# Differential attention of a two-layer hybrid step, rewritten as 72 rounds with transposes two rounds late

## The chip, the cores and the metric

The program runs on one core of a Trainium2 chip. The metric is device time in microseconds (us), from launch to the last output. A time with a decimal point below is a time of this kernel unless another unit is named. Engines are called as the profile calls them: PE (TensorE matmuls) with PEld (its weight loads), DVE (VectorE), ACT (ScalarE), POOL (GpSimd), SP (SyncE, which here issues transfers).

## What is computed

A two-layer denoising step: layer 0 has differential attention, layer 1 grouped-query attention, each followed by a convolutional feed-forward network. The change touches layer 0's attention alone. Cut to that part, for the 1024 sample tokens (which also see 128 cached keys) and the 128 prompt tokens:

```python
def diff_qkv(h, w_qkv, rope):                      # 8 heads, 2 x 64 columns each
    q, k, v = jnp.split(h @ w_qkv, 3, axis=-1)
    ...
    q, k = rot(q), rot(k)                          # rotary embedding, sample only
    return q, k, v

def block(qb):                                     # one block of 128 queries, one head
    p1 = softmax(q1 @ k1.T * scale)
    p2 = softmax(q2 @ k2.T * scale)
    a = p1 - lam * p2
    return a @ v
...
o = rms_norm(o, subln_w) * (1.0 - lam_init)
x = x + g_a * (o @ w_o)
```

Everything is in float32. Beside the tokens' own work, this phase also computes the adaptive-norm parameters of later layers (`silu(cond) @ mod_w`), in 40 slices that are spread over it.

## The kernel before

`phase_diff_attention` (L1297 to L1849) holds the whole phase. Each engine has its own program, written out in Python, and engines meet only in semaphores. There are 1152 tokens: eight tiles of 128 sample queries (each against 1152 keys, in three banks of 384 columns for each of the two softmaxes) and a ninth tile, the prompt, against its own 128 keys.

A head has ten **steps** (`STEPS`), 0 to 9; steps 1 to 8 compute the scores of tiles 1 to 8. On PE the body is `slices, scores(s), rest of step_uses(h, s)`:

- **M** (L1647): four matmuls of one slice of `mod_w`, in steps 1, 3, 4, 5, 7, 8. DVE adds the result to `acc` (L1800, L1806). ACT issues the load of the next slice (`load_slice`, L1369) once M is done. After each eighth M there is **MT** (L1657), four transposes.
- **scores** (SC, L1713): 18 matmuls into banks 0 to 5. They wait until both exponentials of the tile before are done (`exp`). DVE then takes the two row maxima (L1769) and ACT the two exponentials (L1501) into `e0` (two buffers) and `e1` (one). DVE's `combine` (L1775 to L1778) makes `e0` the difference of the two softmaxes.
- **T** (L1292): nine transposes of the tile *before*, in groups of three columns blocks, each copied by ACT to `pt` (L1486).
- **W** (L206 to L208): one of the nine projection parts (q, k, v, three parts of 384 columns) of the *next* head, 24 matmuls over `wh` and `wl`. ACT copies it out.
- **PV** (L1687): for every second tile, nine matmuls of `pt` with the values; ACT squares and copies the result (L1509, L1486).
- **ST** (L1693) sums the squares, DVE adds (L1783), POOL takes the root (L1595); **BC** (L1698) spreads it over the partitions, DVE multiplies (L1790), POOL splits and stores (L300 to L306).
- **vt** (L1665): nine transposes of the values, all in step 0, ahead of the scores of tile 1. **ck**, **ko** (L1668, L1671): the cached keys and the prompt's keys.

All of these but the scores use two PSUM banks, 6 and 7, **in strict turns** (`Ring`): a use waits until the last use of its bank has been read out, in the order of `step_uses`. That includes ST (two columns wide) and BC. In step 9, the border between heads, PE does T of tile 8, the scores of the next head's tile 0, PV, ST, a further part of projection (`W+`, k of the head after next), BC.

ACT does in a step: the copies of T, then `next_slice`, the exponentials, the copies of W and PV. `w_hi` (L1481) rounds a weight block, which POOL's `w_lo` (L1589) subtracts. The last head has no W and no M. Behind it PE does four blocks of the output projection ahead (`out_bank_ahead`), three of them at the very end.

## Time and profile before

| | us |
|---|---|
| median of three runs | 3524.15 |
| lowest, highest | 3523.22, 3524.66 |
| the profiled execution, launch to end | 3526.85 |
| its span, first to last instruction | 3525.1 |
| differential attention in it, first scores to the phase's last matmul | 110.96 to 909.8 |

The profile is one execution. Of PE the rows give the modelled time of matmuls, which overlap: a duration of one row is longer than its distance from the next. So distances between starts are used to tell what a group costs, and "idle before" what the engine stood still for in front of a row. PEld rows tell the same of the weight loads. The clock column is the granted PE clock as a share of full speed: 1.00 is 2.4 GHz, 0.50 is 1.2 GHz.

### The profile page before, as it was taken

The numbers are of one execution on the slowest core, as the hardware profiler recorded it, in microseconds if no ns is written. First come the engines' busy times: TensorE is split into PE (matmuls) and PEld (weight loads), VectorE is DVE, ScalarE is ACT, GpSimd is POOL, SyncE is SP. The second block draws the span as 40 slices with busy tenths as digits, with TensorE's granted clock in tenths as the row PEclk, the third lists the DMA queues.
The fourth block names the chain that finished last, engine by engine and source line by source line (L and its number), as shares of the span: only waits on it lengthen the run. The fifth ranks groups of instructions, "written<-read, shape, count | busy, mean of one in ns | idle before, by whom it ended". The sixth has DMA issues, their size and how long they took to land. (4 is left out here: it accounts for less than half of the span.)

```text
span 3525.1 us, 51658 instructions
## 1 busy us (share of the span) xinstructions
PE 3310.3 (94%) x20797; PEld 3053.4 (87%) x20797; DVE 1886.6 (54%) x2696; ACT 1185.1 (34%) x2113; POOL 945.4 (27%) x730
## 2 busy tenths in 40 slices
PE   5999999997989999999998999998898999999997
PEld 4777877776989999999988877776798999999997
DVE  4555665655165554554555566665326454555455
ACT  3344444444132212122223556665423111222122
POOL 1122221222333322233334122222143222333221
PEclk9999999998999999999999999999899999999999
DMA  6333333323211111111113111101322111111101
GB/s 243 102 99 107 103 108 99 106 80 130 84 42 42 54 42 42 36 42 36 54 30 87 40 33 28 35 24 35 111 92 65 37 42 36 42 42 53 36 30 60
DMA packets 206659, 229.78 MB, mean 65 GB/s; under 512 B 30564, under 2 KB 173533, under 8 KB 205341
## 3 DMA queue, kind: packets, MB, share of 16 engines
q1 hardware_dynamic: 186973, 162.69, 15.3%
q10 hardware_dynamic: 11664, 42.47, 3.6%
q0 software_dynamic: 7856, 22.29, 1.8%
q8 instruction: 118, 1.93, 0.2%
q14 instruction: 48, 0.39, 0.0%
HBM read 181.79 MB, written 31.98 MB: 61 GB/s over the span
## 5 line engine op out<-in xcount | busy, mean ns | idle before, releaser
L206 PE MATMUL psum<-Hh,wh 128*128 128x384 f32 x3360 | 1141.3, 340 | 36.8 <-ACT Hh L414 16.3
L208 PE MATMUL psum<-Hl,wh 128*128 128x384 f32 x3360 | 1129.3, 336 | 0.0
L207 PE MATMUL psum<-Hh,wl 128*128 128x384 f32 x3360 | 1128.6, 336 | 0.0
L313 DVE SCALAR_TENSOR_TENSOR x<-psum,mod,x 128x384 f32<-128x384 f32 (+2 forms) x768 | 376.8, 514 | 648.5 <-PE psum L208 603.7
L206 PEld LDWEIGHTS psum<-Hh,wh 128*128 128x128 f32 x3360 | 635.4, 189 | 48.0 <-issue 18.6
L207 PEld LDWEIGHTS psum<-Hh,wl 128*128 128x128 f32 x3360 | 635.2, 189 | 0.0
L208 PEld LDWEIGHTS psum<-Hl,wh 128*128 128x128 f32 x3360 | 634.6, 189 | 0.0
L888 POOL TENSOR_TENSOR wl<-wr,wh 128x1024 fp32r<-128x1024 f32 x88 | 219.6, 2495 | 988.2 <-ACT wh L778 988.2
L838 ACT ACTIVATE ff_u<-psum 128x768 f32<-128x768 f32 x86 | 70.0, 814 | 1092.1 <-PE psum L208 1092.1
L1050 DVE SCALAR_TENSOR_TENSOR ff_c<-ff_u,par,ff_c 128x1153 f32<-128x1153 f32 x172 | 371.5, 2160 | 15.6 <-DVE ff_c L1047 5.2
L206 PE MATMUL psum<-ff_ah,ff_dh 128*128 128x384 f32 x1056 | 364.9, 346 | 13.1 <-DVE x L313 8.3
L208 PE MATMUL psum<-ff_al,ff_dh 128*128 128x384 f32 x1056 | 357.3, 338 | 0.0
L207 PE MATMUL psum<-ff_ah,ff_dl 128*128 128x384 f32 x1056 | 357.0, 338 | 0.0
L2476 DVE TENSOR_REDUCE ga_nm<-psum 128x1 f32<-128x1152 f32 x144 | 177.9, 1235 | 104.4 <-PE psum L2343 104.4
L206 PEld LDWEIGHTS psum<-ff_ah,ff_dh 128*128 128x128 f32 x1056 | 199.5, 189 | 31.3 <-DVE x L313 16.1
L1047 DVE TENSOR_SCALAR ff_c<-ff_u,par 128x1153 f32<-128x1153 f32 x86 | 80.1, 932 | 273.6 <-ACT ff_u L840 273.6
L1769 DVE TENSOR_REDUCE da_nb<-psum 128x1 f32<-128x1152 f32 x144 | 171.6, 1233 | 60.8 <-PE psum L1713 60.7
L2356 PE MATMUL psum<-ident,ga_e 128*128 128x128 f32 x1168 | 170.5, 287 | 32.9 <-ACT ga_e L2180 31.3
L207 PEld LDWEIGHTS psum<-ff_ah,ff_dl 128*128 128x128 f32 x1056 | 200.2, 190 | 0.0
L208 PEld LDWEIGHTS psum<-ff_al,ff_dh 128*128 128x128 f32 x1056 | 200.0, 189 | 0.0
L2356 PEld LDWEIGHTS psum<-ident,ga_e 128*128 128x128 f32 x1168 | 130.7, 145 | 77.5 <-ACT ga_e L2180 51.5
L2180 ACT ACTIVATE ga_e<-psum,ga_nm,ga_r 128x1152 f32<-128x1152 f32 x144 | 174.9, 1216 | 48.4 <-DVE ga_nm L2480 45.0
(229 smaller groups left out, 4257.5 us busy)
## 6 DMA issues: line engine op xcount, KB each, us to landing
wr<-w_up SPq DMA_DIRECT2D x88, 512.0 KB, 3.8
ff_dr<-w_down SPq DMA_DIRECT2D x22, 1024.0 KB, 6.0
da_mw<-mod_w ACTq DMA_DIRECT2D x40, 512.0 KB, 3.9
wr<-mod_w ACTq DMA_DIRECT2D x40, 512.0 KB, 4.8
wr<-w_qkv_diff SPq DMA_DIRECT2D x24, 512.0 KB, 19.2
x<-x_save SPq DMA_DIRECT2D x16, 576.0 KB, 6.7
in_mw<-mod_w SPq DMA_DIRECT2D x8, 1024.0 KB, 10.6
Hh<-oh_save SPq DMA_DIRECT2D x14, 576.0 KB, 9.7
```

Source lines behind the costliest of these rows:

```text
L206: pe.matmul(out, w_hi, m_hi, start=start, stop=False)
L207: pe.matmul(out, w_lo, m_hi, start=False, stop=False)
L208: return pe.matmul(out, w_hi, m_lo, start=False, stop=stop)
L313: last = dve.scalar_tensor_tensor(g.x[:, m, lo:hi], g.PS[:, bank, lo - n * NB:hi - n * NB], g.mod[:, gate + m, cond:cond + 1], g.x[:, m, l ...
L838: act.activation(u[:, 1:1 + 2 * NB].rearrange("p (n t) -> p n t", n=2), PS[:, s:s + 2, 0:NB], ACT.Copy)
L888: pool.tensor_tensor(g.wl[:, j % 2, :, :], g.wr[:, j % 2, :, :], g.wh[:, j % 2, :, :].bitcast(F32), ALU.subtract).then_inc(b.w_lo, 1)
L1047: dve.tensor_scalar(c, u[:, 0:PADT], tap(0), bias, ALU.mult, ALU.add).then_inc(b.conv, 1)
L1050: dve.scalar_tensor_tensor(c, u[:, step:step + PADT], tap(step), c, ALU.mult, ALU.add).then_inc(b.conv, 1)
L1769: dve.reduce_max(b.nb[:, m:m + 1], banks(g, m, t), AX.XY if t < QT else AX.X, negate=True).then_inc(b.nmax, 1)
L2180: act.activation(like_banks(b.e[:, m, :], t), banks(g, m, t), ACT.Exp, bias=b.nm[:, 1, m:m + 1], scale=b.r[:, j % 2, t, m:m + 1], accum_ou ...
L2356: last = pe.transpose(out[:, c, :], b.e[:, m, (c0 + c) * P:(c0 + c + 1) * P], g.ident[:, :])
L2476: dve.reduce_max(b.nm[:, 0, m:m + 1], banks(g, m, t), AX.XY if t < QT else AX.X, negate=True).then_inc(b.mx, 1)
```

## The change

Heads no longer have borders. The eight heads of nine tiles become 72 **rounds**; in round r PE computes the scores of tile r, and handles the transposes of tile **r - 2** (before: r - 1). Two further rounds at the end empty the pipe.

- A tile's nine transposes go in as four ahead of the scores (`in_front`), four behind them, and the ninth into columns 384 to 511 of the bank that the projection part of the round uses (`rider`). ACT copies it right behind the projection's copy. ACT's exponentials wait for it (`transposed`), since they overwrite `e0`. Where there is no projection (last head) the ninth is a use of its own.
- ST, BC, ck and ko leave the two banks in turns: they write columns 384 and up of the score banks (`spot`), ahead of the scores, after the exponentials of the round before. DVE reads ST's ahead of the first maximum and BC's between the two maxima.
- M moves from ahead of the scores to behind W, in rounds 3 to 8 of a head; `accumulate` moves to the end of DVE's round.
- PV waits for its copies in three pieces (chunks 0, 4, 8), and falls in rounds 3, 5, 7 of a head and 0, 1 of the next.
- vt moves to rounds 1 and 2, behind W. `W+` is gone: each of the nine rounds has one part, k's first in round 0.
- At the end the four blocks of `out_bank_ahead` stand between the last T, PV, ST and BC.

```diff
-class Ring:
-    def wait_free(self, eng, free, name):
-        n = self.before + self.names[name]
-        if self.head is not None or n >= 2:
-            eng.wait_ge(free[WORK + n % 2], self.earlier(name))
...
+class Turns:
+        for use in uses:
+            self.order[use] = len(self.order)
+            if use[0] in own:
+                continue
+            place, turns = "AB"[turns % 2], turns + 1
+            self.place[use], self.prior[use] = place, count.get(place, 0)
...
-    SLOTS = [(h, s) for h in range(HEADS - 1) for s in (1, 3, 4, 5, 7, 8)]
+    SLOTS = [(h, s) for h in range(HEADS - 1) for s in (3, 4, 5, 6, 7, 8)]
...
+    def in_front(r):
+        uses, tile = [], turned_tile(r)
+        if tile:
+            uses.append(("T",) + tile + (0,))
+        uses += means(r) + spreads(r)
+        if r < ROUNDS and at(r)[0] < LAST:
+            uses += {2: [("ck", at(r)[0] + 1)], 3: [("ko", at(r)[0] + 1)]}.get(at(r)[1], [])
+        return uses
+
+    def behind(r):
+        uses, tile = [], turned_tile(r)
+        if tile and tile[1] < QT:
+            uses.append(("T",) + tile + (1,))
+            if rider(r) is None:
+                uses.append(("T",) + tile + (2,))
+        if r >= ROUNDS:
+            return uses + weighted(r)
+        h, s = at(r)
+        if h < LAST:
+            uses.append(project_use(r))
+        uses += slice_uses(h, s) + weighted(r)
+        return uses + {1: [("vt", h, 0)], 2: [("vt", h, 1), ("vt", h, 2)]}.get(s, [])
...
+    def spot(use):
+        if use[0] == "ST":
+            return PS[:, 0, NB:NB + 2]
+        if use[0] == "BC":
+            n = PAIRS[use[2]][1]
+            if use[1] == LAST and use[2] >= 2:
+                return PS[:, 3, 0:n * P].rearrange("p (c q) -> p c q", c=n)
+            return PS[:, 3:3 + n, NB:NB + P]
+        return PS[:, {"ck": 5, "ko": 4}[use[0]], NB:NB + P]
...
+            def project(use, tile):
...
                 ring.wait_free(pe, free, use)
+                if tile is not None:
+                    transposes(g, pe, PS[:, bank, NB:NB + P], b.e0[:, (TILES * tile[0] + tile[1]) % 2, :], 8, 1).then_inc(b.turned, 1)
+                linear_bank(g, pe, bank, g.wh[:, slot(h, x)], g.wl[:, slot(h, x)], n).then_inc(b.full, 1)
...
+            def softmax(r):
+                t = at(r)[1]
+                if r >= 2:
+                    transposed(act, r - 2)
...
+            for r in range(ROUNDS):
+                for use in in_front(r):
+                    if use[0] == "T":
+                        do(use, r)
+                scores_free(r)
+                for use in in_front(r):
+                    if use[0] != "T":
+                        do(use, r)
+                scores(r)
+                for use in behind(r):
+                    do(use, r)
+            pe.wait_ge(b.exp, 2 * ROUNDS)
+            for r in (ROUNDS, ROUNDS + 1):
+                for use in in_front(r) + behind(r):
+                    do(use, r)
+                out_bank_ahead(g, pe, b, r - ROUNDS, Y0)
...
+            for r in range(ROUNDS):
+                h, s = at(r)
+                for use in means(r):
+                    mean_square(use, r)
+                maximum(r, 0)
+                for use in spreads(r):
+                    normalise(use, r)
+                maximum(r, 1)
...
+                combine(r)
+                for use in slice_uses(h, s):
+                    accumulate(use)
```

Two places show the order. First PE, head 0, from the end of one tile's work through the next scores to the next projection. Before (PV, BC, M, scores of tile 6, nine transposes of tile 5, W):

```order
L1687 MATMUL psum<-da_pt,da_v 128x256 x9
L1698 MATMUL psum<-ident,da_r 128x128 x2
L1647 MATMUL psum<-da_mw,sc 32x512 x2
L1647 MATMUL psum<-wr,sc 32x512 x2
L1713 MATMUL psum<-da_nkh,da_nqh 128x384 x2
L1713 MATMUL psum<-da_nkh,da_nql 128x384 x2
...
L1713 MATMUL psum<-da_nkl,da_nqh 128x384 x2
L1292 MATMUL psum<-ident,da_e 128x128 x9
L206 MATMUL psum<-Hh,wh 128x384
```

Changed (M now the last part of its round; then T, BC, the scores of tile 7, T, W):

```order
L1702 MATMUL psum<-da_mw,sc 32x512 x2
L1702 MATMUL psum<-wr,sc 32x512 x2
L1278 MATMUL psum<-ident,da_e 128x128 x4
L1762 MATMUL psum<-ident,da_r 128x128 x2
L1789 MATMUL psum<-da_nkh,da_nqh 128x384 x2
L1789 MATMUL psum<-da_nkh,da_nql 128x384 x2
...
L1789 MATMUL psum<-da_nkl,da_nqh 128x384 x2
L1278 MATMUL psum<-ident,da_e 128x128 x5
L192 MATMUL psum<-Hh,wh 128x384
```

The nine transposes are split four and five around the scores, and nothing but M or PV stands between W and the next four.

Second ACT, head 0, the step whose end rounds the next k weights. Before (`da_pt` is the copy of a transpose group, `da_e` an exponential, `wh` the rounding of the weights):

```order
L1486 ACTIVATE da_pt<-psum 128x3x128 x3
L1373 DMA da_mw<-mod_w 128x1024
L1374 DMA wr<-mod_w 128x1024
L1501 ACTIVATE da_e,da_l<-psum,da_nb 128x1152 x2
L1486 ACTIVATE da_vt<-psum 128x384
L1481 ACTIVATE wh<-wr 128x1024
```

Changed, from the copies of round 7's transposes to those of round 8's:

```order
L1554 ACTIVATE da_pt<-psum 128x4x128 x2
L1582 ACTIVATE da_e,da_l<-psum,da_nb 128x1152 x2
L1538 ACTIVATE da_vt<-psum 128x384
L1541 ACTIVATE da_pt<-psum 128x128
L1591 ACTIVATE da_sq<-psum 128x256
L1592 ACTIVATE da_o<-psum 128x256
L1426 DMA da_mw<-mod_w 128x1024
L1427 DMA wr<-mod_w 128x1024
L1532 ACTIVATE wh<-wr 128x1024
L1554 ACTIVATE da_pt<-psum 128x4x128 x2
```

The slice's load moved from ahead of the exponentials to behind W's and PV's copies, and the rounding of the weights now stands right ahead of the next round's transpose copies.

## Rows read from the trace of the kernel before

**Rows 1.** Windows (stretch, length, busy by engine, clock, DMA): a head; the last head.

```profile
208.00:304.00 96.00, 89.66 (x595) 75.48 (x594) 58.39 (x80) 43.71 (x88) 22.53 (x28) 1.00 0.35 103
784.00:880.00 96.00, 76.89 (x459) 64.69 (x457) 52.72 (x81) 43.94 (x88) 19.80 (x25) 0.84 0.34 119
```

**Rows 2.** Waits of PE, then PEld, 113 to 810: total us, times, longest.

```profile
PE psum L1292 <- ACT da_pt L1486: 12.4, 49, 0.3
...
PE psum L1657 <- ACT da_o L1486: 0.9, 2, 0.5
```
```profile
PEld psum L1292 <- ACT da_pt L1486: 23.9, 49, 0.5
...
PEld psum L1647 <- ACT da_v L1486: 1.1, 6, 0.2
```

**Rows 3.** Timeline of PE, head 1: start, us, line, operation, count, idle before.

```profile
260.15 4.05 PE L1687 MATMUL psum<-da_pt,da_v 128*128 128x256 f32 x18
264.04 0.61 PE L1698 MATMUL psum<-ident,da_r 128*128 128x128 f32 x4
264.95 0.62 PE L1647 MATMUL psum<-da_mw,sc 128*32 128x512 f32 x2 [0.30 <-ACT da_o L1486]
...
265.94 0.45 PE L1713 MATMUL psum<-da_nkh,da_nqh 64*128 64x384 f32 x2
...
267.74 0.87 PE L1292 MATMUL psum<-ident,da_e 128*128 128x128 f32 x6
268.86 0.55 PE L1292 MATMUL psum<-ident,da_e 128*128 128x128 f32 x3 [0.25 <-ACT da_pt L1486]
269.24 0.44 PE L206 MATMUL psum<-Hh,wh 128*128 128x384 f32 x1
...
273.51 0.50 PE L1693 MATMUL psum<-ones_v,da_sq 128*128 128x1 f32 x4
273.94 0.45 PE L1713 MATMUL psum<-da_nkh,da_nqh 64*128 64x384 f32 x2
```

**Rows 4.** Timeline of PE: first scores of heads 0, 1, 7; last small scores; the next phase.

```profile
110.96 0.44 PE L1713 MATMUL psum<-da_nkh,da_nqh 64*128 64x384 f32 x2 [1.36 <-DVE da_nql L1256]
...
209.28 0.44 PE L1713 MATMUL psum<-da_nkh,da_nqh 64*128 64x384 f32 x2
...
810.65 0.46 PE L1713 MATMUL psum<-da_nkh,da_nqh 64*128 64x384 f32 x2
...
878.16 0.47 PE L1713 MATMUL psum<-da_nkh,da_nqh 64*128 64x128 f32 x2 [2.54 <-ACT da_e L1501]
...
910.76 0.41 PE L206 MATMUL psum<-Hh,wh 128*128 128x384 f32 x1 [0.93 <-PEq L1396]
```

**Rows 5.** Timeline of PE, last head: two steps.

```profile
837.40 0.45 PE L1713 MATMUL psum<-da_nkh,da_nqh 64*128 64x384 f32 x2
...
839.19 0.88 PE L1292 MATMUL psum<-ident,da_e 128*128 128x128 f32 x6
...
843.85 0.69 PE L1713 MATMUL psum<-da_nkh,da_nqh 64*128 64x384 f32 x2 [2.54 <-ACT da_e L1501]
...
847.02 2.38 PE L1292 MATMUL psum<-ident,da_e 128*128 128x128 f32 x9
850.08 4.12 PE L1687 MATMUL psum<-da_pt,da_v 128*128 128x256 f32 x18 [0.67 <-ACT da_pt L1486]
...
854.58 0.45 PE L1713 MATMUL psum<-da_nkh,da_nqh 64*128 64x384 f32 x2
```

**Rows 6.** Groups by line, 113 to 810: shapes, count, busy, mean ns, idle before.

```profile
L1486 ACT ACTIVATE da_pt<-psum 128x384 f32<-128x384 f32 x168 | 76.3, 489 | 146.5 <-PE psum L1292 146.5
L1481 ACT ACTIVATE wh<-wr 128x1024 fp32r<-128x1024 f32 x20 | 21.1, 1054 | 0.0
```
```profile
L1769 DVE TENSOR_REDUCE da_nb<-psum 128x1 f32<-128x1152 f32 x112 | 146.8, 1352 | 50.0 <-PE psum L1713 50.0
L1777 DVE SCALAR_TENSOR_TENSOR da_e<-da_e,da_c 128x1152 f32<-128x1152 f32 x56 | 82.3, 1470 | 2.0
```

**Rows 7.** The tile `wr`, 112 to 880: transfers into it, issue to landing.

```profile
DMA to landing us min/median/max: 4.0/4.8/12.8
```

## What the change will do to the time

> **What bounds the kernel now.** I read in this order: the windows of one head and of the last, the waits of PE and of PEld, PE's timeline of an ordinary step, of the heads' first scores, and of the last head. In a middle head PE is busy 89.66 of 96 us at clock 1.00; in the last only 76.89, at 0.84 [rows 1]. DVE, ACT and POOL have over a third of a head left. So seven heads are bound by PE's own work and by what PE waits for in between, the last by the chain scores, maxima, exponentials, scores.
>
> The starts of the heads give the terms [rows 4]: head 0 takes 209.28 - 110.96 = 98.3 us, heads 1 to 6 take 810.65 - 209.28 = 601.4, or 100.2 each; from the last head's first scores to its small ones 67.5, and from there to the next phase 32.6.
>
> How much of this is waiting? The waits that PEld's records name, 16 kinds in 113 to 810 (first and last shown), add up to 75.6 us; the same of PE, 13 kinds, to 47.0 [rows 2]. They differ since a matmul's modelled end hides part of a stop. An ordinary step decides [rows 3]: six transposes start at 267.74, the next three at 268.86, which is 1.12 us; three take 0.55 and six 0.87, so one more costs 0.107, and six take 0.64. The stop cost 0.48, as PEld has it (23.9 / 49), not 0.25, as PE has it. So I take 75.6 us, 10.8 a head. The Trainium skill, "Perfetto Trace Analysis", section "Identifying the Most-Contended Engine", says that matmul busy time is no good measure since matmuls are pipelined, and sends the reader to the weight loads. By that rule the sum starts from 75.6; by PE's records it would start from 47.0, and this trace sides with the rule. What would follow from 47.0 is a rival below.
>
> **A middle head, worked out new.** What one group costs PE, from start to start without a wait [rows 3]: scores 267.74 - 265.94 = 1.80; W 273.51 - 269.24 = 4.27; PV 264.04 - 260.15 = 3.89; M 265.94 - 264.95 = 0.99; ST 273.94 - 273.51 = 0.43; BC at most its 0.61; three transposes 269.24 - 268.86 = 0.38, so four 0.49 and five 0.60. Where a kind of matmul follows another, the step is in these numbers.
>
> Nothing is removed from PE's work in a middle head, and one thing is added: the transposes are split in two, 0.49 + 0.60 in place of 0.38 + 6 x 0.107 = 1.02. A head is then 9 W, 38.4; eight scores and the small ones (0.5 by the length of three such pairs), 14.9; transposes 8 x 1.09 + 0.2 = 8.9; PV 4 x 3.89 and the small one 0.3, 15.9; ST 1.9; BC 4 x 0.61 + 0.3 = 2.7; nine value transposes at 0.107 with two entries, 1.2; ck and ko 0.3; 40 M in seven heads, 5.7; MT 0.4. Sum **90.3**. That fits: 100.2 - 10.8 = 89.4, plus 8 x 0.07 and a few more seams.
>
> Where the waits go. *Copy of a transpose group*: the three groups shared two banks, so the third waited for the copy of the first. Now each use is a bank of its own that was copied a projection ago. *M behind PV* (0.30 in [rows 3]): M now stands behind W and ahead of PV, and takes the bank of the second group of transposes. *ST, BC, ck, ko*: they no longer take turns. *Border*: vt, T, PV in a row were three uses deep into two banks; now W or M is between them.
>
> What is new and late:
> - Round 8 of a head. ACT does, behind round 7's PV, square and copy (0.7), the issue of two loads (0.8) and the rounding of k's weights, 1.05 [rows 6]; only then the copy of round 8's first four transposes, some 0.6 (three blocks take 0.49 [rows 6]). That is 3.2 us after PV's end. PE comes to the ninth transpose, which is to use that bank, after 0.49 + 0.43 + 0.5 + 0.49, or 1.9. It waits 1.3.
> - DVE's `accumulate` now follows `combine`. The scores' end to both exponentials is 843.85 - 839.19 = 4.66 [rows 5], the combination 1.47 [rows 6] with small ones around it some 2.2, the addition 0.7: 7.6 us after the scores' end. Next round's second transposes want that bank 0.60 + 4.27 + 0.99 + 0.49 + 0.61 + 1.80 = 8.8 after it. The rotary steps of the next head fill DVE's wait for the exponentials (two maxima, 2 x 1.35 [rows 6], leave 1.9 of 4.66) and take the rest of the slack: 0 to 0.5 in rounds 4 and 7.
> - ACT's copy of W is now two copies, 0.8 together; M (0.99) covers it where PV or the next transposes want the bank. 0.1 in nine rounds.
> - The load of a slice is issued behind M or PV, not at the start of a step. It lands in 4.8, at most 12.8 [rows 7], with 0.8 to issue; the next M comes 6.4 to 7.6 after. Nothing at the median; at the worst 7 us, where a load meets that of a weight block. I take 0 to 0.3 a head.
> I take 2.5 us a head for these (bounds 1 and 6): 92.8. **Six heads: 6 x (100.2 - 92.8) = 44.4 less.**
>
> **Head 0.** It lacks the preceding head's tail (two PV 4.2, its transposes 1.3, ST and BC 1.7), and W has left the time ahead of the first scores. Those waited for DVE's rotary chain [rows 4] 1.36 us behind W+; that chain is not touched, so they start at the same time, behind an idle PE of 1.36 + 4.27 = 5.6. Such a stop lowers the clock: in the last head, behind 2.54 idle, scores took 847.02 - 843.85 = 3.17 and nine transposes 3.06 at the lower level before PV ran at the higher [rows 5]. So some 6 us at half speed, 3 more. 92.8 - 7.2 + 3 = 88.6, counted to the next head's first scores: **9.7 less**, bounds 7 and 12.
>
> **The last head.** Nothing fills PE here. A step without PV and one with it took 854.58 - 837.40 = 17.2 us [rows 5]. New: the round without PV is the chain 1.80 + 4.66 plus BC, which stands between exponentials and scores, 0.6: 7.1. In the round with PV, PE does 1.80 + 1.09 + 3.89 + ST 0.43, and PV waits some 0.6 for the copy of its bank (it waited 0.67 [rows 5]): 7.8. At full clock a pair is 14.9. But behind the round without PV PE is idle for 2.5 to 3 us, as before, so scores, transposes and the start of PV run at half clock: 1.4 + 0.6 + 0.7 more, 17.5. Three pairs: 1 more (7 less at full clock). The two rounds ahead of them took 16.5 and take 15, now with the PV of head 6 in them; the end, 32.6, is 17.1 of output blocks, 1.3 of phase change and 14.2 of the rest; there the output blocks now stand in the pauses, and the rest is 11.5. Together **2.5 less** (bounds 11 less, 5 more). The outputs of earlier heads, which the first output block wants, load as before well ahead of it.
>
> **Sum.** 44.4 + 9.7 + 2.5 = 56.6; 3526.85 - 56.6 = 3470.2 for the profiled execution. That one lies 2.7 above the median, so I forecast **3468** against 3524.15.
>
> **Rivals.**
> - *A, the last head keeps the full clock.* PE is idle a little less than before, since four transposes stand in the middle of the pause. Then it gives 11 and not 2.5: 3459. For it: 0.84 in the last head is near the edge; against: 2.54 idle was enough each time.
> - *B, the engines behind the ring are later than I count*: the slice's load meets a weight block, or ACT's queue in rounds 1, 4 and 8. 5 to 6 us a head: 6 x 3 more, 3488.
> - *C, PE's own records are right.* 47.0 to win, 20 us of new waits and seams to pay: 27 less, 3497.
> - *D, slower.* PE runs its queue in order. Four transposes now stand ahead of the scores and wait for a bank, or for `combine`; if that is late, the scores are late, their exponentials too, and with these the next round. The place is DVE's last piece in rounds 3 to 8, the addition of M, with 1.2 us of slack without and nearly none with rotary steps. It decides once it is late by more than 56.6 / 40 = 1.4 us in each of the 40 M rounds; at 2 us the kernel is 3548. Against it: half of these rounds have a PV, 3.9 us more.
> - *E, the rounds don't do what they say*, because each is held by `turned` and not by PE: ACT's exponentials wait for the ninth transpose. It comes 1.1 us after the scores, the first maximum takes 1.35 [rows 6], so this can't decide while the banks are free. The time would be near the old, 3524.
>
> **How the numbers follow.** The forecast 60, A 14, B 14, C 6, D 3, E 3 in 100. The range has to hold 80: forecast, A and B, with their bounds: 6 heads by 1.5 less or by 3.5 more, last head 8 less: **3452 to 3490**. Faster by over 0.2% (7 us, about what a measurement of this kernel can tell from no change) is the forecast with A, B and C: 0.94; within 0.2% E: 0.03; slower D: 0.03.
>
> **What would show it.** Right: middle heads at 92 to 94 us from first scores to first scores; the wait of transposes for `da_pt` and of M for `da_o` gone from PEld's list; the first scores at 111 and at half clock; in round 8 PE waiting a good microsecond for a copy by ACT; the last head's steps in turn 7 and 10. Wrong: a head over 97, with PE's transposes waiting for DVE's `da_acc` (D) or M for a transfer (B); scores in the last head at 1.80 throughout (A). My weakest terms are the 2.5 a head and the clock of the last head.

## The result and the profile after

The changed kernel takes **3491.8 us** (median; 3490.1 to 3493.0) against 3524.4: a ratio of 0.9907, 95% interval 0.9893 to 0.9921. The forecast was 3468, with a range up to 3490. The sign was right, the size was not: 33 us were won and not 56. Measured a second time, again beside the kernel before, it was 3494.8 against 3524.0, ratio 0.9915 (0.9901 to 0.9928).

The profiled execution took 3490.1 us, its span is 3488.3; before these were 3526.85 and 3525.1. Windows first (stretch, length, busy of PE, PEld, DVE, ACT and POOL, clock, DMA), a head and the last head, which answer to [rows 1]. The second window of [rows 1], 784 to 880, is not the last head alone: that head begins at 810.65, so the window holds 26.65 us of head 6, at clock 1.00. The row that compares is shown first; it is of the kernel before:

```profile
810.65:907.73 97.08, 77.97 (x442) 66.45 (x442) 42.37 (x74) 38.88 (x79) 22.29 (x31) 0.81 0.32 116
```

```profile
390.00:486.00 96.00, 92.78 (x620) 79.71 (x619) 58.84 (x82) 44.28 (x88) 24.52 (x29) 1.00 0.38 110
...
772.42:869.50 97.08, 77.60 (x477) 67.51 (x476) 43.88 (x75) 40.06 (x84) 22.49 (x31) 0.91 0.33 116
```

PE is busy 92.78 of 96 us, where it was 89.66. In the last head its busy time is the same (77.60 against 77.97), but the clock is 0.91 and not 0.81. The timeline of PE at the borders, which answers to [rows 4]:

```profile
111.39 0.69 PE L1789 MATMUL psum<-da_nkh,da_nqh 64*128 64x384 f32 x2 [6.58 <-issue]
...
200.69 0.44 PE L1789 MATMUL psum<-da_nkh,da_nqh 64*128 64x384 f32 x2
...
772.42 0.44 PE L1789 MATMUL psum<-da_nkh,da_nqh 64*128 64x384 f32 x2
...
873.89 0.41 PE L192 MATMUL psum<-Hh,wh 128*128 128x384 f32 x1 [4.19 <-PEq L1447]
```

With these starts the whole difference can be laid beside the forecast's terms:

| stretch | before | after | forecast | measured | miss |
|---|---|---|---|---|---|
| up to the first scores | 110.96 | 111.39 | 0 | +0.4 | 0.4 |
| head 0 | 98.3 | 89.3 | -9.7 | -9.0 | 0.7 |
| heads 1 to 6 | 601.4 | 571.7 | -44.4 | -29.6 | 14.8 |
| last head to the next phase | 100.1 | 101.5 | -2.5 | +1.4 | 3.9 |
| behind that | 2614.3 | 2614.4 | 0 | 0 | 0 |

So one of heads 1 to 6 takes 95.3 us where 92.8 was forecast: three quarters of the miss. (The table adds up to 36.8 us, the difference of the two profiled executions; that of the medians is 32.6.) What PE still waits for in 113 to 772 (total us, times, longest), which answers to [rows 2]:

```profile
PE psum L1755 <- ACT da_o L1592: 14.4, 27, 0.8
PE psum L1747 <- DVE mod L447: 4.1, 3, 2.5
PE psum L1278 <- ACT da_pt L1541: 3.6, 7, 0.5
PE psum L1278 <- ACT da_k L1538: 3.1, 7, 0.5
PE psum L1702 <- ACT da_pt L1541: 1.2, 4, 0.3
PE psum L1747 <- ACT da_pt L1541: 0.3, 1, 0.3
```

L1755 is ST, L1747 is PV, L1278 T (and vt, MT), L1702 M; L1789 are the scores, L1762 is BC. The two rows of L1278 are the value transposes (vt) of rounds 1 and 2. The two old stops are gone, as forecast: T for a copy (12.4 us in 49 stops [rows 2]), and M for `da_o`, of which the trace of the kernel before has

```profile
PE psum L1647 <- ACT da_o L1486: 8.4, 19, 0.6
```

No stop of M for a transfer is there. But 27 stops of ST, which stood nowhere in the forecast, make up half of what is left. One such place, head 3, between rounds 3 and 4 on PE (start, us, line, operation, count, idle before):

```profile
431.47 4.15 PE L1747 MATMUL psum<-da_pt,da_v 128*128 128x256 f32 x18
435.46 0.60 PE L1278 MATMUL psum<-ident,da_e 128*128 128x128 f32 x4
436.52 0.58 PE L1755 MATMUL psum<-ones_v,da_sq 128*128 128x1 f32 x4 [0.46 <-ACT da_o L1592]
437.03 0.44 PE L1789 MATMUL psum<-da_nkh,da_nqh 64*128 64x384 f32 x2
```

ST sums squares that ACT makes from PV's result. PV is done with its starts at 435.46; only four transposes stand between it and ST, 1.06 us to the next start instead of 0.49, and ST takes 0.51 instead of 0.43. Before, a whole projection stood there [rows 3].

### The profile page after: what moved, and what is told of

The parts are those of the page before. It is cut to its first block and busy times, and to the rows that moved or that the text cites. A ratio compares the mean times of both kernels' runs of the same rounds, so it can differ in the third digit from the quotient of the medians.

```text
span 3488.3 us, 51766 instructions
## 1 busy us (share of the span) xinstructions
PE 3287.2 (94%) x20797; PEld 3044.4 (87%) x20797; DVE 1875.5 (54%) x2696; ACT 1186.9 (34%) x2113; POOL 951.9 (27%) x730
## 5 line engine op out<-in xcount | busy, mean ns | idle before, releaser
L2254 ACT ACTIVATE ga_e<-psum,ga_nm,ga_r 128x1152 f32<-128x1152 f32 x144 | 175.0, 1217 | 47.9 <-DVE ga_nm L2554 44.4
```

The costliest lines, as they stand in the source:

```text
L2254: act.activation(like_banks(b.e[:, m, :], t), banks(g, m, t), ACT.Exp, bias=b.nm[:, 1, m:m + 1], scale=b.r[:, j % 2, t, m:m + 1], accum_ou ...
```

## The experiments

All edits are to the changed kernel; each was timed beside the kernel before, on the same chip, so the ratios compare, and medians of different rows only to some 3 us, as the first two rows show. The last three columns are of the one profiled execution; "last head on" is the stretch from the last head's first scores to the next phase.

| run | median us (range) | ratio, 95% | head 0 | heads 1 to 6 | last head on |
|---|---|---|---|---|---|
| changed kernel | 3491.8 (3490.1 to 3493.0) | 0.9893 to 0.9921 | 89.3 | 571.7 | 101.5 |
| the same again | 3494.8 (3492.4 to 3495.4) | 0.9901 to 0.9928 | 89.4 | 571.5 | 103.3 |
| ST later | 3476.6 (3474.9 to 3479.7) | 0.9850 to 0.9883 | 87.4 | 557.5 | 105.5 |
| MT's addition first | 3487.2 (3486.7 to 3490.0) | 0.9881 to 0.9914 | 89.3 | 567.5 | 103.2 |
| blocks at the end | 3487.7 (3486.3 to 3488.7) | 0.9882 to 0.9915 | 89.0 | 571.3 | 102.3 |
| no spare columns | 3531.4 (3526.3 to 3537.5) | 1.0013 to 1.0032 | 94.5 | 606.3 | 103.1 |
| DVE 1.2 us later | 3502.4 (3499.4 to 3504.4) | 0.9918 to 0.9951 | 89.5 | 581.1 | 104.5 |
| one more pass at the start | 3489.4 (3488.1 to 3491.1) | 0.9883 to 0.9916 | 87.1 | 573.1 | 102.8 |
| ACT's copies first, last head | 3491.4 (3487.0 to 3492.3) | 0.9890 to 0.9923 | 89.1 | 571.2 | 98.4 |
| all repairs | 3470.8 (3470.1 to 3475.0) | 0.9835 to 0.9868 | 85.9 | 555.4 | 102.8 |
| without the early rounding | 3467.5 (3466.8 to 3470.1) | 0.9828 to 0.9854 | 86.7 | 552.2 | 104.1 |
| POOL's subtraction in round 8 | 3463.9 (3463.0 to 3467.4) | 0.9816 to 0.9843 | 84.4 | 547.8 | 106.1 |
| and pauses filled | 3458.2 (3457.2 to 3465.8) | 0.9804 to 0.9831 | 85.9 | 547.9 | 99.5 |

Where in a head a run wins is seen in the distances from scores to scores on PE, head 3, rounds 0 to 8:

| run | 0 | 1 | 2 | 3 | 4 | 5 | 6 | 7 | 8 | head |
|---|---|---|---|---|---|---|---|---|---|---|
| changed kernel | 12.05 | 8.59 | 8.84 | 13.23 | 8.72 | 13.24 | 8.71 | 13.24 | 7.68 | 94.3 |
| ST later | 11.12 | 8.59 | 9.31 | 12.41 | 8.59 | 12.65 | 8.60 | 12.64 | 8.16 | 92.1 |
| no spare columns | 12.89 | 8.57 | 9.50 | 14.11 | 9.50 | 14.05 | 9.56 | 14.05 | 8.22 | 100.4 |
| DVE 1.2 us later | 12.04 | 8.58 | 8.83 | 13.23 | 8.71 | 13.53 | 8.71 | 13.60 | 7.38 | 94.6 |
| all repairs | 11.12 | 8.60 | 9.31 | 12.41 | 8.59 | 12.65 | 8.60 | 14.22 | 7.35 | 92.9 |
| POOL's subtraction in round 8 | 11.12 | 8.60 | 9.30 | 12.41 | 8.59 | 12.65 | 8.60 | 12.65 | 7.30 | 91.2 |

**ST one round later.**

```diff
     def means(r):
-        return [("ST",) + u[1:] for u in (weighted(r - 1) if r >= 1 else [])]
+        return [("ST",) + u[1:] for u in (weighted(r - 2) if r >= 2 else [])]
     def spreads(r):
-        return [("BC",) + u[1:] for u in (weighted(r - 2) if r >= 2 else [])]
+        return [("BC",) + u[1:] for u in (weighted(r - 3) if r >= 3 else [])]
```

(`ko` moves to another bank's spare columns, and the end of the phase gets the ST that is now left over.)

> Edit: the sums of squares (ST) and their spread (BC) of an output slice each stand one round later; nothing else moves and the same work is done. In the trace of the changed kernel the four transposes and ST in front of the scores take 1.07 + 0.50 us behind a PV round, where they take 0.49 + 0.43 without a wait, and ST is held by ACT's squares and copy. Theory (ST's place behind PV is the first part of the miss): three rounds a head lose 0.65 less and the border round 0.8 less, while round 8 waits 0.6 more behind ACT's rounding of k's weights; 2.1 us a head, so middle heads at 93.2 instead of 95.3, and with 1 to 2 us in the last head 3477 us against 3491.8. Rival 1 (ACT is what is late, not PE's order: the next instruction that wants ACT waits instead, the scores' banks or the transposes' copy): heads stay at 95, 3491. Rival 2 (PE's records overstate the stop because ends of matmuls are modelled): half of it, 3485.

Measured: 3476.6, 15 less, and heads 1 to 6 at 92.9 on the mean. PE at the same kind of place:

```profile
465.72 4.15 PE L1748 MATMUL psum<-da_pt,da_v 128*128 128x256 f32 x18
469.71 0.60 PE L1278 MATMUL psum<-ident,da_e 128*128 128x128 f32 x4
470.14 0.61 PE L1763 MATMUL psum<-ident,da_r 128*128 128x128 f32 x4
470.68 0.33 PE L1790 MATMUL psum<-da_nkh,da_nqh 64*128 64x128 f32 x2
...
472.48 0.33 PE L1278 MATMUL psum<-ident,da_e 128*128 128x128 f32 x1 [0.66 <-ACT da_pt L1554]
```

From PV's next start to the scores it is 0.97 us, which is what the transposes and BC cost by themselves. Both rivals fall: heads did not stay at 95, and the gain is 15 us and not half of that. The last row is the price: in round 8 PE now gets to its fifth transpose before ACT has rounded k's weights and copied the first four. That is the stop that the forecast had at 1.3 us; in the changed kernel PE had already stood still for ACT at ST, so only 0.3 of it was seen.

**MT's addition ahead of the combination.**

```diff
+                for use in slice_uses(h, s):
+                    if use[0] == "MT":
+                        accumulate(use)
                 combine(r)
                 for use in slice_uses(h, s):
-                    accumulate(use)
+                    if use[0] != "MT":
+                        accumulate(use)
```

> Edit: in rounds in which DVE adds the scan's chunk (MT) its addition stands ahead of the combination of the two softmax halves instead of behind it; the same work is done. In the trace of the changed kernel the rounds with MT take 14.95, 16.60, 14.06 and 14.95 us where their like take 13.24. Theory (PV waits for MT's bank because DVE's addition is last in its round): these four rounds fall to 13.3, 7.6 us in all, and one in heads without is unchanged: 3484 us. Rival (the late part is the addition's own operand or DVE's rotary steps ahead of both): the rounds stay at 14 to 16.6, 3491; or the combination is now late and the transposes of the value wait by the 0.5 us of the addition in those rounds, which takes back 2 us, 3486.

Measured: 3487.2. The rounds with MT in heads 1 to 6 went from 14.95, 16.60, 14.06, 14.95 to 14.05, 14.63, 14.05, 14.06, which is 3.8 us and not 7.6. Head 2, round 7, of the changed kernel: DVE, then PE,

```profile
378.82 0.17 DVE L1853 RECIPROCAL da_rl<-da_l 128x1 f32<-128x1 f32 x1
379.02 0.22 DVE L1854 SCALAR_TENSOR_TENSOR da_c<-da_l,da_rl,lam 128x1 f32<-128x1 f32 x1
379.27 1.42 DVE L1855 SCALAR_TENSOR_TENSOR da_e<-da_e,da_c 128x1152 f32<-128x1152 f32 x1
380.61 0.15 DVE L1856 SCALAR_TENSOR_TENSOR da_el<-da_l 128x1 f32<-128x1 f32 x1
380.79 0.26 DVE L447 TENSOR_TENSOR mod<-psum,par 128x16 f32<-128x16 f32 x2
```

```profile
381.10 1.13 PE L1747 MATMUL psum<-da_pt,da_v 128*128 128x256 f32 x4 [2.48 <-DVE mod L447]
```

and of the edited one, where PV waits 0.51 for an addition that stands behind the third rotary step:

```profile
378.06 4.15 PE L1747 MATMUL psum<-da_pt,da_v 128*128 128x256 f32 x18 [0.51 <-DVE mod L447]
```

The mechanism holds, the size was doubled: I had taken 13.24 as the floor, but a round with MT also has MT's own work, which is 0.91 us from start to start (376.65 to 377.56 on PE in the changed kernel, 0.31 of it M's wait for a copy), and that stays. Rounds of 14.05 have no wait for DVE left.

**The blocks at the end.**

```diff
-                out_bank_ahead(g, pe, b, r - ROUNDS, Y0)
+                if r == ROUNDS:
+                    out_bank_ahead(g, pe, b, 0, Y0)
...
-                    out_bank_ahead(g, pe, b, 2, Y0)
+                    out_bank_ahead(g, pe, b, 1, Y0)
...
+            out_bank_ahead(g, pe, b, 2, Y0)
             out_bank_ahead(g, pe, b, 3, Y0).then_inc(b.ahead, 1)
```

> Edit: of the four blocks of the output projection ahead of the phase's end, PE does one (not three) before the last spread (BC) and two (not one) behind it; the same work is done. In the trace of the changed kernel PE's last instruction of the phase is followed by 4.19 us in which PE's sequencer waits, against 0.93 before, and GpSimd's first instruction of the next phase waits 6.9 us behind its last one of this phase. Theory (the end of the phase waits for GpSimd's queue to drain, some 6 us behind its last piece, the root for the last slice, and the output blocks behind the last spread are what hides it): the gap falls from 4.2 to about 1, of which the blocks no longer in the pause give back 0 to 1: phase's end 2 to 3 us earlier, 3489 us. Rival 1 (the gap is a fixed cost of the changed code, such as fetching the next phase's instructions): the gap stays at 4.2 and the time at 3491 to 3492. Rival 2 (the four blocks merely change places: the last slice's chain is the longest, and PE then idles 4 us more ahead of it): gap 1, but the last spread 3 us later, 3491.

The end of the phase in the changed kernel, POOL and then the edited one, POOL and PE:

```profile
866.48 0.46 POOL L288 TENSOR_TENSOR Hl<-da_y,Hh 128x128 fp32r<-128x128 f32 x1
873.85 0.27 POOL L864 MEMSET ff_u<- 128x1 f32 x6 [6.92 <-POOLq L1447]
```

```profile
865.18 0.46 POOL L288 TENSOR_TENSOR Hl<-da_y,Hh 128x128 fp32r<-128x128 f32 x1
...
873.48 0.27 POOL L864 MEMSET ff_u<- 128x1 f32 x6 [7.84 <-POOLq L1447]
```

```profile
873.52 0.41 PE L192 MATMUL psum<-Hh,wh 128*128 128x384 f32 x1 [0.95 <-PEq L1447]
```

PE's gap went from 4.19 to 0.95, so it is no fixed cost of the code. What bounds the phase change is most likely the end of POOL's program: its first instruction of the next phase comes 6.92 us behind its last one in all eight traces in which PE stands still for 4.19. The other engines fit less well. At another phase border of the same trace of the changed kernel (80.28) the next phase starts 0.94 us behind DVE's last operation and 1.78 behind ACT's, where here DVE had been done for 7.28 and ACT for 17.04. But no run moved POOL's last operation alone, so this is inferred and not shown. Before, POOL's own gap was 10.64 us, which PE's output blocks covered, and PE's gap was 0.93 [rows 4]. The stretch from the last small scores to the next phase was 33.1 in the first and 31.9 in the second execution of the changed kernel, and is now 30.8 (842.73 to 873.52): 1.1 to 2.3 us less, not the whole 3.2 by which PE's gap shrank. The median is 4.1 lower than the first and 7.1 lower than the second measurement of the changed kernel, which is more than the traces give.

**The ninth block in a bank of its own again.**

```diff
     def rider(r):
-        return tile if tile and tile[1] < QT and r < ROUNDS and at(r)[0] < LAST else None
+        return None
```

> Edit: the part 'ninth block in the projection's bank' undone: in all rounds the ninth transpose takes a bank of its own behind the five others instead of spare columns of the projection's bank; the same work is done otherwise. This tests the forecast's statement that the spare columns are what makes every use of a bank independent of a copy made in the same round. Theory (spare columns carry the gain): PE waits in each round for ACT's copy of the second group of transposes, 0.4 to 0.5 us, 56 rounds, 25 us more than the changed kernel: 3517. Rival 1 (the order of the rounds carries the gain, since a bank behind the second transposes is wanted only by the projection, 0.6 later): 0 to 5 us more, 3493. Rival 2 (the pool of banks turns one use faster and M and PV collide with DVE's additions too): 50 us more, slower than before, 3540.

Measured: 3531.4, slower than the kernel before. (Its ten times spread over 11 us, and the trace is of the fastest, 3526.3; what the others lose more isn't in it.) Most rounds with a ninth transpose lose 0.8 us, not 0.45. Waits of PE in 113 to 812, and one of the stops, the last row by its weight loads:

```profile
PE psum L192 <- ACT da_pt L1554: 31.8, 55, 0.7
```

```profile
456.63 0.76 PE L1278 MATMUL psum<-ident,da_e 128*128 128x128 f32 x5
457.98 0.44 PE L192 MATMUL psum<-Hh,wh 128*128 128x384 f32 x1 [0.58 <-ACT da_pt L1554]
457.98 0.19 PEld L192 LDWEIGHTS psum<-Hh,wh 128*128 128x128 f32 x1 [0.82 <-ACT da_pt L1554]
```

So the spare columns carry all of the gain in the middle heads: without them heads 1 to 6 take 34.6 us more, when the change had won 29.6, and the new order by itself is 4.9 us slower there than the old one. The rows also show how a stop is to be priced: idle time is given as 0.58, but from T to W it is 1.35 instead of 0.52, so the stop costs **0.83**, and the weight load's row has 0.82 of it: PE's modelled ends hide the rest. That agrees with the rule that the prediction went by, of the Trainium skill ("Perfetto Trace Analysis", section "Identifying the Most-Contended Engine"): matmul busy time is no good measure of TensorE, and the weight loads are to be read instead.

**DVE's last piece 1.2 us later.**

```diff
                 combine(r)
+                if slice_uses(h, s):
+                    dve.reduce_max(b.junk[:, r:r + 1], b.cos[:, 0:1024], AX.X)
                 for use in slice_uses(h, s):
                     accumulate(use)
```

> Edit to the changed kernel: in each of the 41 rounds with a piece of the modulation, DVE does one more reduction over 128x1024 (some 1.2 us, by the reductions over 128x1152 that take 1.36) between the combination and the addition; its result is used by nothing. Work is added, none is left out. It prices the rival in which the accumulation is late. From the trace of the changed kernel: behind a round with PV the addition ends 2.8 us ahead of the next transposes, so nothing is lost; behind a round without PV but with rotary steps it ends 0.9 ahead, so 0.3 to 0.5 is lost in round 4 of seven heads, perhaps in 6 and 8 as well; the four rounds with MT lose 1.2 more each. Theory (the addition has slack in most rounds, the forecast's rival D was far off): 5 to 12 us slower than the changed kernel, 3500. Rival (what is late behind DVE is late in every round, D): 0.7 or more in 40 rounds, 3520 or more. Rival 2 (DVE has slack of microseconds everywhere): 3492.

Measured: 3502.4, 10.6 more, as the theory had it. Rounds 5 and 7, whose transposes want the bank of the round with rotary steps before them, lose 0.29 and 0.36 each, MT rounds 1.1 to 2.9, the others nothing; round 8 gives 0.3 back. Waits of PE in 113 to 783:

```profile
PE psum L1278 <- DVE da_acc L1891: 6.2, 12, 0.9
```

With 1.22 us put in and 0.3 lost, the slack behind a round with rotary steps is 0.9 us. The forecast's rival D had the right place, but 1.2 us more in every one of its rounds cost 9.4 us in six heads, where its 56 would have been needed.

**One more pass at the start.**

```diff
-            for use in FIRST:
+            for use in FIRST[:-1]:
                 do(use, 0)
+            use = FIRST[-1]
+            ring.wait_free(pe, free, use)
+            linear_bank(g, pe, ring.bank(use), g.wh[:, slot(0, "v")], g.wl[:, slot(0, "v")], 2)
+            do(use, 0)
```

> Edit to the changed kernel: PE computes the last value block of head 0 (24 matmuls of the first projection) twice into the same bank, ahead of the first scores, so that it is idle for 1.4 to 2 us there instead of about 6; work is added, its result is the same. In the trace of the changed kernel the first scores start at 111.39 behind 6.58 us of idle PE and take 3.18 us at half clock, where others take 1.79. Theory (the idle stretch lowers the clock, and the start is set by DVE's rotary chain): the first scores start at the same time, take 1.8 us, the next transposes and values run at full clock too, head 0 is 2 to 3 us shorter, 3489 against 3491.8. Rival (the scores would start later, behind the extra pass or its bank): 0 to 3 us later, 3492 to 3495. Rival 2 (the clock stays low whatever PE does, since the scores' own start is what counts): no change.

Measured: 3489.4. Windows of the first round, the changed kernel and the edited one (the clock is the last column but two):

```profile
111.39:119.80 8.41, 8.41 (x42) 7.73 (x42) 3.63 (x5) 2.58 (x4) 0.00 (x0) 0.70 0.00 0
```

```profile
112.22:118.40 6.18, 6.18 (x43) 5.68 (x44) 2.85 (x4) 2.58 (x4) 0.00 (x0) 1.00 0.00 0
```

Behind 6.58 us without work the first round is at 0.70 of the clock and takes 8.4; behind 2.45 it is at 1.00 and takes 6.2. But it is not certain: of the five kernels profiled with this pass, two took 7.7 in that round, behind 2.40 and 2.42. In time, 2.4 us less than the first measurement of the changed kernel is no more than its two measurements differ by, so the gain rests on the traces.

**ACT's copies first, in the last head.**

```diff
+                early = r < ROUNDS and at(r)[0] == LAST and at(r)[1] in (1, 2)
+                for use in behind(r) if early else []:
+                    if use[0] == "vt":
+                        value_out(use)
+                    if use[0] == "PV":
+                        outputs(use)
                 if r < ROUNDS:
                     softmax(r)
```

> Edit to the changed kernel: in rounds 1 and 2 of the last head ACT copies the outputs (PV) and values (vt) ahead of the round's exponentials instead of behind them; the same work is done. In the trace of the changed kernel the four transposes in front of the next round wait there 3.87 us for ACT's output and 2.85 us for ACT's value copy, and the two rounds take 8.77 and 8.78 where the forecast had 7.5 each. Theory (the bank that these transposes want is held by a copy that ACT does only behind the exponentials, and the exponentials themselves wait for DVE, so the copy fits ahead of them): rounds of 7.3 to 7.8, 2 to 3 us less, 3489. Rival (the scores behind the transposes wait for the exponentials anyway, so the transposes' wait is cover and not cost, or the clock takes the gain back because PE is idle as long): less than 1 us, 3491.

The transposes in front of rounds 2 and 3 in the changed kernel, and those in front of round 2 with the ST behind them (L1761) in the edited one:

```profile
787.59 1.09 PE L1278 MATMUL psum<-ident,da_e 128*128 128x128 f32 x4 [3.87 <-ACT da_o L1592]
...
797.89 0.63 PE L1278 MATMUL psum<-ident,da_e 128*128 128x128 f32 x4 [2.85 <-ACT da_v L1562]
```

```profile
784.37 0.63 PE L1278 MATMUL psum<-ident,da_e 128*128 128x128 f32 x4 [0.36 <-ACT da_o L1592]
787.46 0.38 PE L1761 MATMUL psum<-ones_v,da_sq 128*128 128x1 f32 x2 [2.46 <-ACT da_e L1582]
```

Rounds 1 and 2 fell from 8.77 and 8.78 to 6.92 and 7.53, 3.1 us. But of 6.7 us of waits 5.2 remain under another name: ST and BC, behind the same exponentials as the scores, take 2.46 and 2.07, and the transposes keep 0.7. In the medians (3491.4 against 3491.8 and 3494.8) this gain can't be told from nothing, and the one trace doesn't carry it either: 1.1 of the 3.1 us is that round 2's scores ran at full clock there (1.79 for 2.87), and in the three kernels below that have this edit and ST later but no filled pauses the two rounds took 17.5, 18.5 and 19.1, where ST later without it took 17.9. So a gain by this edit is not shown.

**The changed kernel again.**

> The changed kernel as it is, once more. In six of the eight profiled executions of edits of it the last head took 70.9 to 71.5 us from its first scores to its small ones, also where the edit is far from the last head; in the first execution of the changed kernel itself it took 68.3, with scores there at 1.76 to 2.9 us and PV at 3.99 throughout. If the clock of the last head differs between executions of one kernel, this one shows 68 to 72 with its middle heads unchanged within 0.1 us (95.98, 97.65, 94.30, 95.12, 96.00, 92.68), and times that spread by 3 us or so. If the edits caused it, the last head takes 68.3 again.

Its last head took 71.4 us to the small scores, where the first execution had 68.3, with every round of heads 1 to 6 equal within 0.05. The scores took 3.03, 2.64, 2.30 and 3.18 us in four rounds, 1.79 in the others; in the first execution 2.87, 2.79, 2.57. The clock from its first to its small scores was 0.90 in the first and 0.86 in the second. So the clock of the last head differs between executions of one kernel, and 3 us of any comparison of single executions here is that.

**All repairs together.** Beside those above: `w_hi` for k's weights stands, in round 7, ahead of ACT's square and copy.

```diff
                     if use[0] == "PV":
+                        if r < ROUNDS and at(r)[1] == 7 and at(r)[0] + 2 < HEADS:
+                            w_hi(at(r)[0] + 2, "k")
                         outputs(use)
```

> All repairs together on the changed kernel: ST and BC one round later, MT's addition ahead of the combination, the output blocks as in the run for the phase's end, the pass that keeps the clock ahead of the first scores, ACT's outputs ahead of the exponentials in rounds 1 and 2 of the last head, and ACT's rounding of k's weights in round 7 ahead of its square and copy. If each is a cost of its own and they add up: 15 (ST) + 4.5 to 7.6 (MT) + 3 (end) + 2 to 3 (clock at the start) + 2 to 3 (last head) + 6 x 0.7 (round 8, where transposes wait for ACT with ST out of the way) = 31 to 36 us less, 3457. If the gains are the same slack counted twice (what PE gains in one place it waits for in the next): no more than 20 us less, 3471 or above.

Measured: 3470.8. The gains don't add up, and the table of rounds shows where: round 8 fell to 7.35, but round 7 rose from 12.65 to 14.22. On DVE, POOL and PE, head 1:

```profile
277.95 0.16 DVE L1866 RECIPROCAL da_rl<-da_l 128x1 f32<-128x1 f32 x1
278.15 2.36 DVE L1867 SCALAR_TENSOR_TENSOR da_c<-da_l,da_rl,lam 128x1 f32<-128x1 f32 x1
...
282.07 0.69 DVE L1904 TENSOR_TENSOR da_acc<-da_acc,psum 128x512 f32<-128x512 f32 x1
```

```profile
278.15 2.34 POOL L1654 TENSOR_TENSOR wl<-wr,wh 128x1024 fp32r<-128x1024 f32 x1 [5.61 <-ACT wh L1532]
```

```profile
282.90 0.63 PE L1278 MATMUL psum<-ident,da_e 128*128 128x128 f32 x4 [1.39 <-DVE da_acc L1904]
```

A product of one column, 0.22 us elsewhere, took 2.36, from the start of POOL's subtraction to its end. Everything of DVE's behind it was 2.1 us late, and what the slack didn't take PE lost: 1.39 us in its row, 1.57 in the round.

**Without the early rounding, and with it but POOL's subtraction moved.** The first takes the last edit out again; the second keeps it and moves `w_lo` from round 7 to round 8 of POOL's program, behind the storing of an output:

```diff
-                if h + 2 < HEADS and s == 7:
+                if h + 2 < HEADS and s == 8:
                     w_lo(h + 2, "k")
```

> The run of all repairs without the early rounding of k's weights by ACT. With it, round 7 of a head took 14.22 us where 12.64 stood without it: GpSimd's subtraction on these weights (2.34 us) then falls on DVE's small product of round 7, which took 2.36 us beside it and takes 0.22 otherwise. Theory (an operation of DVE on SBUF that starts beside GpSimd's is held until that one is done): without the early rounding round 7 is back at 12.64 and round 8 at 8.15, so 0.73 us a head are won, six times, 4.4 us: 3466 against 3470.8. Rival (round 7 is late since MT and ST were moved together): 14.2 stays, with round 8 slower by 0.85: 3476.

> The run of all repairs with the early rounding by ACT, but GpSimd's subtraction on k's weights stands in round 8, behind the storing of an output, and no longer in round 7. Theory (what cost 1.6 us in round 7 was GpSimd beside DVE, not ACT's rounding): round 7 at 12.65 and round 8 at 7.3 to 7.5, so 1.6 us a head less than with all repairs: 6 x 1.6 = 9 us, 3461. Rival 1 (ACT's rounding ahead of PV's output is the cost): round 7 stays at 14.2, 3471. Rival 2 (the subtraction now meets DVE's rounding of the queries and the additions of round 8, and the next weights load late): round 8 or round 0 of the next head 1 to 2 us longer, 3467 or more.

Measured: 3467.5 and 3463.9. In the first, round 7 is back at 12.64 and round 8 at 8.15, as its theory had it, so MT and ST together are not the cost. In the second, round 7 is back at 12.65 with ACT's early rounding still in it, and round 8 at 7.30: neither rival of that run stands. The same product in round 7 and in round 8:

```profile
277.08 0.22 DVE L1867 SCALAR_TENSOR_TENSOR da_c<-da_l,da_rl,lam 128x1 f32<-128x1 f32 x1
...
285.87 2.42 DVE L1867 SCALAR_TENSOR_TENSOR da_c<-da_l,da_rl,lam 128x1 f32<-128x1 f32 x1
```

The 2.2 us are still paid, now in round 8, where the small tile leaves DVE time for it. A middle head takes 91.3. But the last head took 106.1 us to the next phase, with four scores of 2.3 to 3.2 us.

**Pauses filled.** In the last head the four transposes in front of rounds 2, 3, 5 and 7 are done five times into their own bank.

```diff
                 ring.wait_free(pe, free, use)
+                if h == LAST and t in (0, 1, 3, 5) and use[3] == 0:
+                    for _ in range(4):
+                        transposes(g, pe, PS[:, ring.bank(use), :], b.e0[:, (TILES * h + t) % 2, :], c0, n)
```

> The fastest version so far (all repairs, GpSimd's subtraction in round 8), and in the last head PE does the four transposes in front of rounds 2, 3, 5 and 7 five times into their own bank: sixteen matmuls more each time, 1.7 us by 0.107 each, in the place where PE otherwise idles 2.1 to 2.5 us for ACT's exponentials. Work is added, the result is the same. In that version the scores behind these pauses took 3.18, 3.18, 2.79 and 2.27 us, where 1.78 is usual, and the stretch from 760 to 783 was at clock 0.57. Theory (the pauses are what lowers the clock in the last head, and half clock is what its rounds lose; the forecast's rival A, with its 8 us, is about this): all scores at 1.8 to 2.0, clock over 0.95 in the last head, rounds 1 to 3 shorter by 1.4 each and by half of what PE does at half clock in round 2 (4 us or so), last head 64 to 67 us instead of 72.4, 3457 against 3463.9. Rival (the exponentials' chain is the bound and the low clock only uses its slack): the scores are faster but the rounds no shorter than by 1 us in all, 3463. Rival 2 (the extra transposes come late themselves and push the scores): 1 to 2 us slower, 3466.

Measured: 3458.2, and 99.5 us in the stretch that took 106.1. (The medians are 5.7 apart, on two chips; one of the five times with the filling, 3465.8, lies among those without it.) Windows of rounds 1 to 3 of the last head, of the run with POOL's subtraction in round 8 and of the filled one:

```profile
752.39:782.91 30.52, 23.80 (x119) 19.33 (x118) 16.77 (x24) 13.51 (x28) 9.33 (x11) 0.66 0.07 22
```

```profile
753.89:777.57 23.68, 19.71 (x151) 16.60 (x150) 15.28 (x22) 13.49 (x29) 9.36 (x11) 1.00 0.06 20
```

The three rounds take 23.7 us for 30.5. The run of all repairs and the one without the early rounding, neither of them filled, took 26.5 and 28.2 there, at clock 0.81 and 0.76, so 3 to 7 us are gained. Behind round 4 the clock fell all the same (0.62 in round 5), and from its first to its small scores the last head took 67.2 us at 0.92, where 64 to 67 at over 0.95 was expected. In round 4 again a small product of DVE (0.15 us elsewhere) had met a subtraction of POOL's, on the output's weights; the maxima and exponentials came some 2 us late and PE stood still for 2.38 us:

```profile
778.92 2.32 DVE L1872 SCALAR_TENSOR_TENSOR da_el<-da_l 128x1 f32<-128x1 f32 x1
...
785.55 1.01 PE L1765 MATMUL psum<-ones_v,da_sq 128*128 128x1 f32 x4 [2.38 <-ACT da_e L1582]
```

## Why the prediction missed, point by point

- *A middle head, its work*: 90.3 us without waits. In the run with POOL's subtraction in round 8, head 3 takes 91.2, and PE's rows have 1.2 us of waits in it. That term stands; so does the choice of the weight loads' sum of stops, 75.6, since a stop was measured at 0.83 where PE's row has 0.58 and the weight load's 0.82. Rival C (3497) therefore had the right neighbourhood for a wrong reason. One stop is in the 47.0 and not in the 75.6: M for a transfer, 4.8 us in six stops, which only PE's list of the kernel before names. With it the check of 90.3 would have read some 88.7 and not 89.4.
- *The new and late things, 2.5 us a head*: **the step that failed**. They came to 5.0 us (95.3 less 90.3), at the upper end of the bounds 1 and 6. The prediction went through ACT's and DVE's queues for round 8, the accumulation, the split copy and the load, and asked of ST and BC only whether they still took turns. That ST now stands right behind PV, whose result ACT must square first, was not asked. Its price by the run is 2.4 us a head net of what round 8 then takes back (14.3 us in six heads); the miss in these heads is 14.8. MT was forecast as 0.4 us a head of PE work; its addition behind `combine` cost another 4.2 us in six heads. Other new waits were smaller than forecast, as the next points show.
- *Round 8, 1.3 us*: seen at 0.3, since ST had already waited for the same engine. With ST out of the way it is 0.9. The stop was real and stood behind another one.
- *The accumulation, 0 to 0.5 in rounds 4 and 7*: 0, but for the rounds with MT above. The slack is 0.9 us.
- *The slice's load, 0 to 0.3*: 0. No stop of M for a transfer; rival B, which gave a time (3488) next to the one measured, was wrong in what it named; its number is luck.
- *Head 0, 9.7 less*: 9.0, in part by luck. First scores at 111.39 at half clock, as forecast, but the clock's price was 2.2 us (8.42 against 6.17 in the first round) and not 3, while ST's place, which stood nowhere, cost 1.9 here (89.3 against 87.4).
- *The last head, 2.5 less*: 1.4 more, and 3.2 more in the second execution. The forecast's own terms (15, 52.5, 29.9) give 97.4, which is 2.7 less. The three pairs took 50.9, where 52.5 was forecast; their rounds without PV took 6.67 each but for the first, those with it 8.67 to 10.14. The first two rounds took 17.5, not 15: rounds 1 and 2 have no projection, so the next transposes meet a bank that ACT frees only behind its exponentials. The end took 33.1, not 29.9; PE's gap in it grew by 3.3, by what I take for POOL's end behind a shorter cover. I had carried over the phase change at 1.3 without asking what hid it.
- *The range, 3452 to 3490*: its upper end took 3.5 more a head but nothing of the last head's own bound of 5 more. With heads at 95.3, still inside theirs, and a last head that came late as well, the time fell outside.
- *Rival A*: its sign, scores at 1.80 throughout, did not come: behind the four long pauses they were slow in three places in the first execution and in all four in the second. The clock from first to small scores was 0.90 and 0.86, where it was 0.79 before, from one execution; whether the change did that is not shown. That filling the pauses gives the clock back is shown by the last run, for three rounds.

## What to carry to other kernels

When an order of work is rewritten, go through each operation that is moved and ask two things of it: who makes its operand, and how much work now stands between that and this. A wait that the old order hid under a long block, ST's here, is in no row of the old profile. A bank that is freed by an engine whose queue has the critical chain in front of the copy is as good as held by that chain. And the end of a phase is an operation, too: it can wait for an engine whose last instruction came late, even if that engine has nothing left to do.

## What the runs showed of the hardware

- **DVE beside POOL.** Small operations of DVE on SBUF that fell on a subtraction of POOL's (2.34 to 2.54 us) took 2.3 to 2.4 us against 0.15 and 0.22. In the changed kernel it is a rounding of 128x1152 (`da_nqh`) in round 8 that does so, in six heads: it took 2.69, where it takes 0.75 to 1.19 when it meets none. Operations that read PSUM weren't held: `da_acc`, with one operand in PSUM, took 0.69 beside the subtraction in seven heads of the kernel before, and a maximum over the scores 1.35, as elsewhere. The Trainium skill, "SBUF — State Buffer", section "Who interferes with whom", states that whichever issues first keeps the shared ports for the whole instruction; the trace agrees, and the small held ones end within 0.03 us of the subtraction. Which of the two came first is in the rows only for `da_el`, 0.24 us behind the subtraction's start in the last run; `da_c` starts within 0.01 of it in the rows above. Moving one such meeting a head by one round took heads 1 to 6 from 555.4 to 547.8. The kernel before has it as well (`da_c` at 201.46 takes 2.40).
- **The end of a phase.** Where PE's output blocks don't cover it, 6.92 us lie between POOL's last operation of this phase and its first of the next, and PE stands still for 4.19; covered, for 0.93 to 0.95. That POOL is the cause is inferred.
- **The clock in a chain with pauses.** Behind pauses of 2.1 to 2.5 us on PE in the last head the next scores took anything from 1.77 to 3.18 us, differently in each execution; behind 0.3 to 0.8 us they took 1.8 in every one. A stretch at 0.66 of the clock went to 1.00 with 1.7 us of added transposes in its pauses, and got shorter, though PE had more to do.
- **A seam.** A projection followed by M takes 4.37 us, otherwise 4.27 to 4.29; PV behind M 3.99, otherwise 3.88.
